# The remainder of the corner operand, made by VectorE at the end of a group's list in place of GpSimd

## What was changed

The loop of 22 corner remainders leaves GpSimd's program. VectorE's list gets the same subtraction, 128 x 512, after `low(1, q + 1)` (or `down_low(h, 1)` in the last list of a part) and before `rest(q - 1)`.

```diff
@@ gpsimd @@
-            for q in range(FB):
-                s = fast_slot(3)
-                pool.wait_ge(op_hi[3], q + 1)
-                pool.tensor_tensor(wl[:, s, 0:QT], fast_stage(pair_slab(q) + 1)[:, QT:2 * QT],
-                                   wh[:, s, 0:QT].bitcast(F32), ALU.subtract).then_inc(op_lo[3], 1)
@@ vector @@
+            def corner_low(q):
+                s = fast_slot(3)
+                dve.wait_ge(op_hi[3], q + 1)
+                tt(wl[:, s, 0:QT], fast_stage(pair_slab(q) + 1)[:, QT:2 * QT], wh[:, s, 0:QT].bitcast(F32), SUB)\
+                    .then_inc(op_lo[3], 1)
+
...
                         low(1, q + 1)
                     else:
                         down_low(h, 1)
+                    corner_low(q)
                     if q == 0:
```

## The computation

```python
def _swiglu(x, w_gate, w_up, w_down):
    return (jax.nn.silu(x @ w_gate) * (x @ w_up)) @ w_down

for l in range(DEPTH):            # DEPTH 2, 512 tokens, D_MODEL 1024, D_FF 2816
    ...
    x = x + (gate_a * branch_a + gate_b * branch_b) @ w_o[l]
    x = x + _swiglu(_rmsnorm(x, norm2_g[l]), w_ffn_gate[l], w_ffn_up[l], w_ffn_down[l])
```

## Baseline

| | us |
|---|---|
| median of 3 runs | 1523.31 (1523.0 to 1526.86) |
| profiled execution, its own time | 1524.58 |
| its span | 1522.4 |
| PE busy | 1486.8 (98%) |
| VectorE busy | 1099.5 (72%) |
| ScalarE busy | 670.6 (44%) |
| GpSimd busy | 462.0 (30%) |

### One profiled run, no edit

One profiled execution on the slowest core, in us unless ns is written; L12 is line 12 of the kernel. 1 busy time (PEld: TensorE's weight loads), 2 busy tenths in 40 slices (PEclk: granted clock), 3 DMA queues, 4 the chain that ended last, 5 costly groups with the idle time before them and its releaser, 6 DMA issues.

```text
span 1522.4 us, 23041 instructions
## 1 busy us (share of the span) xinstructions
PE 1486.8 (98%) x8954; PEld 1221.0 (80%) x8954; DVE 1099.5 (72%) x1469; ACT 670.6 (44%) x1146; POOL 462.0 (30%) x254
## 2 busy tenths in 40 slices
PE   8999998999999999999999999999999999999998
PEld 3555897878878878887888888887787998998997
DVE  5999888768448997568432782586888995896794
ACT  4563258852452222232332413587435652453361
POOL 0000053544444454443544323444542120110010
PEclk9999999999999999999999999999999999999999
DMA  6568720142333244443437642102331333234223
GB/s 248 163 195 294 296 84 1 43 124 83 97 113 97 77 167 158 145 140 112 163 106 276 214 153 89 56 1 70 111 103 65 111 97 126 84 99 137 70 92 116
DMA packets 73499, 189.51 MB, mean 124 GB/s; under 512 B 23600, under 2 KB 32176, under 8 KB 69296
## 3 DMA queue, kind: packets, MB, share of 16 engines
q1 hardware_dynamic: 41952, 145.18, 28.3%
q10 hardware_dynamic: 31440, 42.87, 8.7%
HBM read 155.52 MB, written 32.51 MB: 124 GB/s over the span
## 4 chain that ended last, share of the span: by engine, by line
PE 67%; DVE 17%; DVEq 5%; ACT 4%; issue 3%; DMA 1%; POOLq 1%; POOL 1%; SPq 0%; ACTq 0%
PE ps L2146 20%; PE ps L2148 20%; PE ps L2147 20%; PE ps L2295 2%; DVE wl L1999 2%; DVE work L1382 1%; ACT prob L1148 1%; PE ps L2201 1%; PE ps L2272 1%; DVEq L1562 1%; DVEq L1509 1%; PE ps L2240 1%; DVE wsum L1990 1%; PE ps L2286 1%; PE ps L2459 1%
## 5 line engine op out<-in xcount | busy, mean ns | idle before, releaser
L632 POOL TENSOR_TENSOR wl<-stage,wh 128x1024 fp32r<-128x1024 f32 x138 | 356.7, 2591 | 645.2 <-ACT wh L730 456.2
L730 ACT ACTIVATE wh<-stage 128x1024 fp32r<-128x1024 f32 (+2 forms) x178 | 181.0, 1023 | 221.9 <-PE ps L2148 103.4
L2146 PE MATMUL ps<-XH,wh 128*128 128x256 f32 x616 | 174.8, 284 | 3.7 <-DVE wl L1999 2.8
L2148 PE MATMUL ps<-XH,wl 128*128 128x256 f32 x616 | 173.8, 282 | 0.0
L2147 PE MATMUL ps<-XLr,wh 128*128 128x256 f32 x528 | 148.5, 281 | 0.0
L2146 PE MATMUL ps<-xg2h,wh 128*128 128x512 f32 x352 | 140.3, 399 | 0.0
L2148 PE MATMUL ps<-xg2h,wl 128*128 128x512 f32 x352 | 139.2, 396 | 0.0
L2147 PE MATMUL ps<-xg2l,wh 128*128 128x512 f32 x352 | 139.2, 396 | 0.0
L2146 PEld LDWEIGHTS ps<-XH,wh 128*128 128x128 f32 x616 | 116.8, 190 | 5.2 <-DVE wl L1999 3.2
L2148 PEld LDWEIGHTS ps<-XH,wl 128*128 128x128 f32 x616 | 116.8, 190 | 0.0
L2201 PE MATMUL ps<-X,slabs 128*128 128x512 f32 x224 | 100.7, 604 | 7.2 <-DMA X<-in_xT 5.8
(11 more groups left out here) (346 smaller groups left out, 3748.0 us busy)
## 6 DMA issues: line engine op xcount, KB each, us to landing
stage<-in_stream SPq DMA_DIRECT2D x178, 512.0 KB, 3.4
stage_more<-in_stream SPq DMA_DIRECT2D x34, 512.0 KB, 3.8
CPTR<-ctd_scr ACTq DMA_DIRECT2D x6, 1664.0 KB, 8.2
slabs<-in_stream SPq DMA_DIRECT2D x17, 512.0 KB, 5.5
InT<-in_scr ACTq DMA_DIRECT2D x6, 1024.0 KB, 6.1
ctd_scr<-CPp SPq DMA_DIRECT2D x4, 1152.0 KB, 7.8
ctd_scr<-CPp ACTq DMA_DIRECT2D x4, 1152.0 KB, 6.6
in_scr<-BPI SPq DMA_DIRECT2D x4, 1024.0 KB, 5.0
```

The costliest lines, as they stand in the source:

```text
L632: pool.tensor_tensor(wl[:, s, :], stage[:, (n - RAW) % STAGES, :], wh[:, s, :].bitcast(F32), ALU.subtract).then_inc(wl_ready, 1)
L730: return act.activation(o, i, ACT.Copy, **kw)
L2146: pe.matmul(o, wt[0], x[0], start=start, stop=False, skip_group_check=onto)
L2148: return pe.matmul(o, wt[1], x[0], start=False, stop=stop, skip_group_check=onto)
```

## Measured

Change in run time: +1.2%.

The changed kernel takes 1542.26 us (median of 4 runs, 1540.29 to 1544.6) against 1524.46 us (4 runs, 1523.0 to 1526.86) before: ratio 1.0116, 95% interval 1.0095 to 1.0137. It is slower by about 18 us, on the side that was forecast, but above the range given.

A forecast was written before the change was run, and what follows sets the result against it. PE and VectorE were taken as almost level, with PE waiting for VectorE's remainders towards each part's end. 16 us, less 1.5, less about 1 us slack a part, gave about 11 us slower: 1534 us, range 1524 to 1541.

The forecast's parts named there:

- the slack of PE: Start of each of the three parts: PE's remaining slack would absorb about 1 us each of the new delay.
- the growth of VectorE's lists: Sixteen lists whose buffer release moves: 2.5 us a pair of standing less 0.5 won, 2.0; 8 pairs, 16 us slower.
- The rival: Theory B of the experiments: almost full VectorE, 0.6 us more work a group wherever placed, 13 us; no chance given.
- GpSimd's subtraction was not free: VectorE addition beside GpSimd's subtraction: 1.63 us against 0.69 alone, so removal returns 0.94 us a group against about 0.7 added.
- The stands: VectorE waiting for the second slab's reload: about 1.8 us in one list and 0.7 in the next, 2.5 a pair.
- The window: From a list's start to the next group's first sum, which needs the load: 1.97 us, or 3.1 with a hid1l remainder.
- the landing time of 3.8 us: Load of the second slab of group q+2: 3.8 us to land, 3.1 at least.
- the lists without it: The other six lists, without the dependence on the reload: 1.5 us taken off the 16 us loss.

## Looking back

### Why the direction was right and the time outside the range

The forecast was 1534 us, 1524 to 1541, made of new stands of VectorE for loads, less some relief, less some slack of PE; 1542.3 were measured. The mechanism was right. What failed are two terms of its sum: the slack of PE, put at 3 us, was 0.7, and the growth of VectorE's lists, put at 16 us, was 18.0.

**The main cause** is the late release of the stage buffer. The reload of the second 512 KB slab for two groups on may be issued only once the corner remainder has been made. At the end of VectorE's list that leaves it 1.8 us of other work, or 2.9 us, before it needs the slab, and a load takes 3.9 us to land (median; 3.1 at least). VectorE stood for loads 16 times, 29.4 us in all, where it had never stood, and PE waited for VectorE in turn: its groups took 15.8 us longer. With the remainder moved to mid-list and nothing else altered the kernel took 1521.2 us instead of 1542.3; with only the release delayed in the kernel before, no work moved, it took 1547.4 instead of 1524.7; with the remainder only one place earlier than in the change it took 1524.4. The rival, that an almost full VectorE simply got more work, is ruled out by the first and the last of these.

**The fixed part of a load.** The Trainium skill, "DMA: Bandwidth & Descriptors", section "Anatomy of one DMA", gives about 2.0 us plus the bytes over 436 GB/s for a transfer that GpSimd issues; an estimate from it for 512 KB is 3.2 us. The loads here are issued by SyncE. The fastest took 3.1 us, near that estimate; the median was 3.9.

**GpSimd's subtraction was not free: right, and the relief a little larger than thought.** The prediction credited 0.94 us a group from the slowed VectorE addition against 0.7 for the new subtraction, 0.5 us a pair of lists, some 5 us in all. After the change every such addition takes 0.69 us, and VectorE is busy 9 us less with 22 instructions more. With the remainder in mid-list two lists took 20.07 us instead of 20.74, 0.67 a pair. In PE's groups the added subtraction alone, with GpSimd's kept, cost 7.8 us; with the remainder in mid-list, added work and relief together gained 2.2; so the relief was worth about 10 us to PE there, an estimate from these two runs. The Trainium skill, "GPSIMD Engine Reference", key points, says that GpSimd shares its SBUF interfaces with VectorE, with contention when a VectorE instruction has two SBUF inputs; the trace agrees: 1.63 us against 0.69 for the same addition.

**The stands: right in kind, too short.** Forecast were 1.8 and 0.7 us, 2.5 a pair. Measured were 2.29 and 1.08 in the lists shown, 3.7 a pair over all (29.4 / 8). The window was read off as 1.97 us, from the start of one instruction to the start of another, while the work in it that can cover a load is 1.80 us (1330.34 to 1332.14 in the kernel after); and the landing time of 3.8 us left out what lies on either side of it. From the end of the remainder to the addition 4.09 us passed: 0.09 to the issue, 3.85 to the landing, 0.15 from there to the start. Most of this error was made up by another, which was luck: apart from the stands the lists got 1.4 us a pair shorter, where 0.5 had been credited, so that the net growth was 2.25 us a pair against the 2.0 forecast. Why it was 1.4 and not 0.8, as VectorE's 9 us over 11 pairs give, is only in part known (its stands for ScalarE ahead of remainders, 3.2 us in all, went to 0.3).

**The sum: which term failed.** Forecast were 16 us for the sixteen lists with this dependence, less 1.5 for the lists without it, less 3 for PE's slack at the start of each part, about 11. Taken from the starts of the first sum in each list, the sixteen lists grew by 18.0 us, the lists that end a part shrank by 1.6, and PE got 15.8 us longer groups, so slack took up only 0.7. The deduction for slack is what failed most, by 2.3 us, then the growth of the sixteen lists, by 2.0. The slack was counted as a buffer against the new delay, one microsecond in each part, but the kernel before had used it up by the end of the first two parts: 84 matmuls took 10.5 us in place of 9.94 in the last groups of the first part, and the last group of the second took 0.4 us more than with the remainder in mid-list, where PE ran at its own pace. What was late at the end of those parts was then late in full. Only in the third, with six groups, had PE kept to 9.94 us throughout (the prediction had read 9.85 from counts of matmuls), and nearly all of the 0.7 us was absorbed there.

**The rest.** With these terms put right the sum is 15.8 us; on the forecast's base of 1523.3 that would be 1539, inside the range of 1524 to 1541. The medians differ by 17.8. In the profiled execution 4.7 us were lost ahead of the groups, chiefly where TensorE's granted clock was at 1.2 GHz (0.51 against 1.00 at 884 to 891 us). In the profiled executions of the four other kernels the groups began at 1165.8 to 1167.0 us, against 1167.9 before and 1172.5 after, so this does not look like a cost of the change; it was not tested by itself, and the other runs of the changed kernel have no trace here. Where their 2 us beyond the groups come from stays open. The upper bound left no room for it, with runs of the unchanged kernel alone reaching from 1521.9 to 1529.0.

### What to carry to other kernels

When an instruction moves, ask what its completion releases, above all a buffer that a transfer waits for. Measure the time from the new release to the first use of the refilled buffer, with waits taken out of it, against the landing time of the transfer: 1.8 us against 3.9, and moving one instruction by one place (1.2 us) decided between no loss and 18 us here. An engine's busy total does not show this: VectorE was busy less after the change and set the pace all the same. And slack that the kernel before has spent by the end of a stretch is not there to be deducted from a new delay.

### What the hardware showed unexpectedly

A GpSimd subtraction of 128 x 512, 1.3 to 2.3 us long, slows the VectorE instruction that starts while it runs, by about 1 us, also when that one is longer. In the run with the added VectorE subtraction it met a remainder of 1024 columns:

```profile
1346.80 2.34 DVE L1999 TENSOR_TENSOR wl<-stage,wh 128x1024 fp32r<-128x1024 f32 x1
...
1351.74 1.22 DVE L1999 TENSOR_TENSOR wl<-wsum,wh 128x1024 fp32r<-128x1024 f32 x1
```

That is 2.34 us against 1.22, 1.1 us lost; the 512-column addition lost 0.9. In the kernel before 18 of the 22 GpSimd subtractions cost a VectorE instruction 0.8 to 1.1 us, three cost one less and one cost none. A VectorE instruction that was already under way was not lengthened: a remainder begun at 1364.66 us took its 1.22 us, the GpSimd subtraction begun under it at 1365.16 took 1.88, and the addition that started next took 1.79 in place of 0.69. Moving such a subtraction from GpSimd to VectorE, where it takes 0.69 us, therefore shortened VectorE's list.
